# Hybrid attention layer: branch outputs kept transposed, values of two heads as 64-column tiles

### What does this kernel compute?

```python
o_a = dilated_mixture(qa, ka, va).reshape(B, S, WIDTH_A)
y_a = rmsnorm(o_a * jax.nn.silu(za), branch_norm_gain_a[layer])
...
o_lat = indexed_sparse_attention(qb, kb, ckv, iq, ik, iw)
o_b = jnp.einsum('bshc,hcd->bshd', o_lat, w_uv[layer]).reshape(B, S, WIDTH_B)
y_b = rmsnorm(o_b * jax.nn.silu(zb), branch_norm_gain_b[layer])
h = h + jnp.concatenate([y_a, y_b], axis=-1) @ w_out[layer]
return rmsnorm(h, final_norm_gain)
```

### What does the change do?

The values of branch A become the stationary operand, 64 columns of one head, and the probabilities stream. Two heads write partitions 0 to 63 and 64 to 127 of one PSUM bank, their matmuls alternating. The gates are divided by the softmax denominators and turned; the outputs are not turned. The product behind branch B's latent output is written the same way. The sum of squares is taken by a matmul of the squared, transposed outputs with a column of ones. Four buffers for turned probabilities replace two, and the order of scores, turns, values, masks and exponentials is changed to pairs. The pad of the values is gone.

```diff
-SCORES_J = {0: 12, 1: 13, 2: 14, 3: 15}
+SCORES_J = {0: 13, 1: 14, 2: 15}
...
-            c = head % GH * P
-            return psum[:, B_VALUES[head // GH], c:c + P]
+            lanes = slice(head % 2 * HD, head % 2 * HD + HD)
+            return psum[lanes, B_VA, head // 2 * P:(head // 2 + 1) * P]
...
-                for j in range(TA):
-                    ins = te.matmul(values_a(head), pt[head % 2][:, j * P:(j + 1) * P],
-                                    va[:, j, head * HD:head * HD + P], start=(j == 0), stop=(j == TA - 1))
-                ins.then_inc(s_pv, 1)
+                for j in range(TA):
...
+                    for head in (2 * p, 2 * p + 1):
+                        ins = te.matmul(values_a(head), va[:, j, head * HD:(head + 1) * HD],
+                                        pt[head % SM_A][:, j * P:(j + 1) * P], start=(j == 0), stop=(j == TA - 1))
...
+            def gate_turn(name, z, count):
+                pe.wait_ge(s_zs, count)
+                turn(name, [z[:, n * P:(n + 1) * P] for n in range(WIDTH // P)])
...
             pair_scores(0)
-            unit("V", 5, {3: lambda: key_turn(3), 7: query_turns})
-            p_turn(0)
-            pair_scores(1)
-            p_turn(1)
-            values(0)
-            pair_scores(2)
+            unit("V", 5, {2: lambda: key_turn(3), 3: lambda: pair_scores(1), 4: lambda: p_turn(0),
+                          6: lambda: p_turn(1), 7: lambda: pair_scores(2)})
+            query_turns()
+            pair_values(0)
...
             scores(9)
             p_turn(6)
-            values(5)
+            p_turn(7)
             scores(10)
-            p_turn(7)
             scores(11)
-            values(6)
-            values(7)
+            pair_values(3)
+            gate_turn(("za",), za, 1)
+            scores(12)
...
+            def y_sums(bank, tiles, squares):
+
+                pe.wait_ge(s_yss, squares)
+                for n in range(tiles):
+                    ins = te.matmul(psum[:, bank, 512 - 1:512], ysq[:, n, :], onecol[:, :], start=n == 0,
+                                    stop=n == tiles - 1)
+                ins.then_inc(s_ysum, 1)
...
-                    ins = te.matmul(psum[:, B_UV[gr], n * P:(n + 1) * P], olat[:, n * P:(n + 1) * P],
-                                    uv[:, c:c + P], start=True, stop=True)
+                    lanes = slice(n % 2 * HD, n % 2 * HD + HD)
+                    ins = te.matmul(psum[lanes, B_UV[gr], n // 2 * P:(n // 2 + 1) * P], uv[:, c:c + HD],
+                                    olat[:, n * P:(n + 1) * P], start=True, stop=True)
...
-            pe.wait_ge(s_ob, 2)
-            y_turn(("yb", 1), ob, (2, 3))
             out_part(1, 1, (4, 5))
-            pe.wait_ge(s_fv, freed(USE_AT[("yb", 1)])[1])
-            out_part(0, 1, (6, 7), s_pb)
+            pe.wait_ge(s_yl, 3)
+            out_part(0, 1, (6,))
+            y_sums(B_UV[1], HB // 2, 3)
+            out_part(0, 1, (7,), s_pb)
...
+            def divide_gate(z, first, exps_done):
+
+                heads = slice(first, first + HA)
+                dve.wait_ge(s_ex, exps_done)
                 step(v.reciprocal(rden[:, heads], denom[:, heads]))
...
+                z3 = z[:, :].rearrange("p (h d) -> p h d", d=HD)
+                v.tensor_tensor(z3, z3, rden[:, heads].unsqueeze(2).to_broadcast([P, HA, HD]), ALU.mult)\
+                    .then_inc(s_zs, 1)
+
+            def gate_a():
+
+                dve.wait_ge(s_pv, HA)
+                dve.wait_ge(s_fa, freed(USE_AT[("za",)])[0])
+                v.tensor_tensor(yaT[:, :, :].rearrange("p n q -> p (n q)"), psum[:, B_VA, :],
+                                zT[:, :, :].rearrange("p n q -> p (n q)"), ALU.mult).then_inc(s_on, 1)
...
             mask(10)
-            p_copy(7)
+            divide_gate(za, 0, HA)
             mask(11)
+            gate_a()
+            mask(12)
```

More of the change, by code:

```diff
@@ L88 @@
 LAG_B = 2
-SCORES_J = {0: 12, 1: 13, 2: 14, 3: 15}
+SCORES_J = {0: 13, 1: 14, 2: 15}
 UV_J = 2
 PART_A = ((), (0, 1), (), (2, 3), (), (4, 5), (), (), (6, 7))
-YA_J, YB_J = 4, 7
+YA_J, ZB_J, YB_J = 4, 0, 7
 USES = [(("iq",), "V"), (("ik", 0), "V"), (("ik", 1), "V"), (("ckv", 0), "A"), (("ckv", 1), "A"),
@@ L102 @@
 USES += [(("K", p, n), "A") for p in range(HA // 2) for n in range(2)]
-USES += [(("qb", 0), "V"), (("qb", 1), "V")]
 for _h in range(HA):
+    if _h == 2:
+        USES += [(("qb", 0), "V"), (("qb", 1), "V")]
     USES += [(("P", _h, 0), "A"), (("P", _h, 1), "V")]
+USES.append((("za",), "A"))
 for _g in range(2):
@@ L108 @@
         USES.append((("PB", _g, _j), "V"))
[L109 to L113, removed]
+        if (_g, _j) == (1, ZB_J):
+            USES.append((("zb",), "A"))
 USE_AT = {name: n for n, (name, _) in enumerate(USES)}
@@ L168, in hybrid_layer @@
         uk2 = sb("uk2", [P, 2 * HD])
-        uv = sb("uv", [P, WIDTH + HD])
+        uv = sb("uv", [P, WIDTH])
         cosd = sb("cosd", [P, T + 1, 2, HALF])
@@ L205, in hybrid_layer @@
         score = sb("score", [P, SEQ])
+        CAUS = cursor[0]
         caus = sb("caus", [P, SEQ])
+        onecol = sb("onecol", [P, 1])
         o = (cursor[0] + 63) // 64 * 64
@@ L224, in hybrid_layer @@
         sm = at("sm", [P, HB, SEQ], F32, U)
-        sm_a = [at("sm_a01", [P, 2, NKA], F32, W0 + 24 * K), at("sm_a23", [P, 2, NKA], F32, U + 24 * K)]
-        pt = [at("pt0", [P, NKA], F32, W0), at("pt1", [P, NKA], F32, W0 + 12 * K)]
+        pt = [at(f"pt{n}", [P, NKA], F32, W0 + (n // 2) * 3 * K + (n % 2) * 12 * K) for n in range(SM_A)]
         phi = at("phi", [P, NPB, WIDTH], F32R, U + 32 * K)
@@ L247, in hybrid_layer @@
         olat = at("olat", [P, WIDTH], F32, UT + 12 * K)
+        sm_a = [at("sm_a0", [P, NKA], F32, W0 + 24 * K), at("sm_a1", [P, NKA], F32, W0 + 27 * K),
+                at("sm_a2", [P, NKA], F32, CAUS), at("sm_a3", [P, NKA], F32, UT + 12 * K)]
+        ysq = at("ysq", [P, HA // 2, P], F32, UT + 8 * K)
+        zT = at("zT", [P, HB // 2, P], F32, UT + 10 * K)
         G = UT + 16 * K
@@ L253, in hybrid_layer @@
         ka = at("ka", [P, TA, WIDTH], F32, G)
-        va = at("va", [P, TA, WIDTH + HD], F32, G + 12 * K)
+        va = at("va", [P, TA, WIDTH], F32, G + 12 * K)
         qbst = at("qbst", [P, HB, P], F32R, G)
-        oa = at("oa", [P, WIDTH], F32, G + 4 * K)
-        ob = at("ob", [P, WIDTH], F32, G + 6 * K)
+        yaT = at("yaT", [P, HA // 2, P], F32, G + 4 * K)
+        ybT = at("ybT", [P, HB // 2, P], F32, G + 6 * K)
         h = at("h", [P, D], F32, G + 8 * K)
@@ L283, in hybrid_layer @@
         B_SUMS = 5
+        B_VA = 7
         B_VALUES = (6, 7)
@@ L390, in _ @@
                 load_w(n)
-            sp.dma_start(uv[:, 0:WIDTH], uv_in).then_inc(s_uv, 16)
+            sp.dma_start(uv[:, :], uv_in).then_inc(s_uv, 16)
             sp.wait_ge(s_tr, USE_AT[("kb", 1)] + 1)
@@ L419, in _ @@
             g.memset(neg_half[:, :], -0.5).then_inc(s_const, 1)
-            g.memset(uv[:, WIDTH:WIDTH + HD], 0.0).then_inc(s_const, 1)
+            g.memset(onecol[:, :], 1.0).then_inc(s_const, 1)
             pool.wait_ge(s_const, HALF + 4)
@@ L500, in _ @@
             pool.wait_ge(s_klo, KT)
-            g.memset(va[:, :, WIDTH:WIDTH + HD], 0.0).then_inc(s_padv, 1)
             pool.wait_ge(s_mi, 1)
@@ L721, in exps, with p_copy, queries_high @@
                 act.wait_ge(s_mk, i + 1)
-                v = sm_a[i % SM_A // 2][:, i % 2, :] if i < HA else sm[:, i - HA, :]
+                v = sm_a[i % SM_A][:, :] if i < HA else sm[:, i - HA, :]
                 a.activation(v, v, ACT.Exp, bias=shift[:, i:i + 1], scale=-1.0,
                              accum_out=denom[:, i:i + 1]).then_inc(s_ex, 1)
+            def p_copy(head):
+                if head >= SM_A:
+                    act.wait_ge(s_pv, head - SM_A + 1)
+                bank_copy(("P", head, 0), pt[head % SM_A][:, 0:512], tbank(("P", head, 0)))
+            def queries_high():
+                for n in range(2):
+                    part_high(("qb", n), (qbst[0:HD, 4 * n:4 * n + 4, :].rearrange("p h q -> p (h q)"),
+                                          tbank(("qb", n), slice(0, HD))))
             key_high(0)
@@ L732, in _ @@
             key_high(3)
-            for n in range(2):
-                part_high(("qb", n), (qbst[0:HD, 4 * n:4 * n + 4, :].rearrange("p h q -> p (h q)"),
-                                      tbank(("qb", n), slice(0, HD))))
-            evac("V", 5)
[L738 to L746, removed]
+            exps(2)
+            p_copy(0)
+            exps(3)
+            p_copy(1)
+            exps(4)
+            evac("V", 5)
+            queries_high()
+            exps(5)
             p_copy(2)
-            exps(4)
             p_copy(3)
-            exps(5)
             exps(6)
@@ L760, in _, with y_squares @@
             exps(11)
-            def y_squares(b, src):
-                a.activation(junk[:, :], src, ACT.Square, accum_out=ms_y[:, b:b + 1]).then_inc(s_yss, 1)
```

(185 more changed lines are left out.)

9 lines of the change are left out of this document (4 added, 5 removed).

### What did one profiled run look like?

The page is one execution under the profiler, slowest core; times in us unless marked ns, Lnnn a source line. Parts: engine busy times, 40 slices in busy tenths (PEclk is TensorE's granted clock), DMA queues, the critical chain, the costliest instruction groups (busy, mean ns, idle before and its releaser), DMA issues.

```text
span 213.9 us, 3330 instructions; the slowest of 8 cores (211.0 to 213.9 us)
## 1 busy us (share of the span) xinstructions
PE 193.9 (91%) x1122; PEld 166.1 (78%) x1122; DVE 156.1 (73%) x348; ACT 127.2 (59%) x263; POOL 126.9 (59%) x151
## 2 busy tenths in 40 slices
PE   0399999999999999989989999999999988999980
PEld 0299999999898888848768888868998867888650
DVE  3389998585579999999599999815756497445452
ACT  2599999176592968415644415796675679524132
POOL 2224440548728799997999928979970490770011
PEclk9999999999999999999999999999999999999995
DMA  4998897814721285496751640002641060000002
GB/s 82 229 320 282 243 299 228 224 41 71 205 71 49 50 189 160 80 234 203 201 191 24 217 155 2 0 0 79 230 142 48 0 179 20 0 0 3 0 0 98
DMA packets 13680, 25.91 MB, mean 121 GB/s; under 512 B 2272, under 2 KB 3424, under 8 KB 13664
## 3 DMA queue, kind: packets, MB, share of 16 engines
q1 hardware_dynamic: 13664, 25.70, 42.8%
HBM read 25.17 MB, written 0.52 MB: 120 GB/s over the span
## 4 chain that ended last, share of the span: by engine, by line
PE 39%; POOL 6%; DMA 4%; issue 3%; ACT 3%; DVE 3%; SPq 1%; POOLq 0%; DVEq 0%
PE psum L836 7%; PE psum L841 7%; PE psum L843 7%; PE psum L842 7%; POOL wlo L430 6%; PE psum L1035 5%; DMA wraw<-wrest 4%; PE psum L1001 2%; PE psum L1014 1%; PE psum L1015 1%; PE psum L1114 1%; ACT yhi L574 1%; DVE plo L1174 1%; DVE sm L1393 1%; ACT phi L574 1%
## 5 line engine op out<-in xcount | busy, mean ns | idle before, releaser
L430 POOL TENSOR_TENSOR wlo<-wraw,whi 128x512 fp32r<-128x512 f32 x56 | 70.9, 1292 | 11.5 <-ACT whi L564 8.5
L841 PE MATMUL psum<-whi,uhi 128*128 128x512 f32 (+1 forms) x128 | 51.1, 399 | 2.2 <-POOL wlo L430 2.1
L843 PE MATMUL psum<-whi,ulo 128*128 128x512 f32 (+1 forms) x128 | 49.0, 383 | 0.0
L842 PE MATMUL psum<-wlo,uhi 128*128 128x512 f32 (+1 forms) x128 | 49.0, 383 | 0.0
L1332 DVE TENSOR_SCALAR_CACHE_REDUCE hits<-score,cand 128x1024 uint8<-128x1024 f32 x31 | 39.6, 1278 | 1.0
L564 ACT ACTIVATE whi<-wraw 128x512 fp32r<-128x512 f32 (+1 forms) x46 | 26.3, 619 | 13.2 <-DMA wraw<-wrest 13.1
L841 PEld LDWEIGHTS psum<-whi,uhi 128*128 128x128 f32 x128 | 24.2, 189 | 9.6 <-POOL wlo L430 6.2
L843 PEld LDWEIGHTS psum<-whi,ulo 128*128 128x128 f32 x128 | 24.2, 189 | 4.0
L842 PEld LDWEIGHTS psum<-wlo,uhi 128*128 128x128 f32 x128 | 24.3, 190 | 3.2
L486 POOL TENSOR_TENSOR flo<-fraw,fhi 128x516 fp32r<-128x516 f32 x8 | 10.5, 1312 | 19.7 <-ACT fhi L601 19.7
L1174 DVE TENSOR_TENSOR plo<-psum,phi 128x512 fp32r<-128x512 f32 x16 | 10.9, 689 | 11.0 <-PE psum L843 7.6
(11 more groups left out here) (226 smaller groups left out, 447.3 us busy)
## 6 DMA issues: line engine op xcount, KB each, us to landing
wraw<-wrest SPq DMA_DIRECT2D x56, 256.0 KB, 3.6
xraw<-xt SPq DMA_DIRECT2D x7, 512.0 KB, 7.4
fraw<-wfirst SPq DMA_DIRECT2D x8, 258.0 KB, 5.7
wraw<-wkeys SPq DMA_DIRECT2D x6, 224.0 KB, 8.0
xraw<-xt SPq DMA_DIRECT2D x2, 256.0 KB, 5.6
caus<-caus SPq DMA_DIRECT2D x1, 512.0 KB, 5.7
h<-xrows SPq DMA_DIRECT2D x1, 512.0 KB, 4.7
fgain<-fgain SPq DMA_DIRECT2D x1, 512.0 KB, 4.9
```

The lines of the kernel that those rows point to most:

```text
L430: g.tensor_tensor(split_of(c, 1)[:, k, 0:CHUNK_W[c]], raw, hi, ALU.subtract).then_inc(s_wlo, 1)
L841: te.matmul(dst, xh, wh, start=first, stop=False, **kw)
L842: te.matmul(dst, xh, wl, start=False, stop=False, **kw)
L843: return te.matmul(dst, xl, wh, start=False, stop=last, **kw)
```

### How fast was the old version?

| what | us |
|---|---|
| time, median of 3 runs | 214.88 (214.51 to 215.61) |
| profiled execution | 215.78 |
| its span on the slowest core | 213.9 (all cores: 211.0 to 213.9) |
| TensorE busy | 193.9 (91%) |
| VectorE busy | 156.1 (73%) |
| ScalarE busy | 127.2 (59%) |
| GpSimd busy | 126.9 (59%) |

### What was expected?

TensorE was taken to set the pace from about 136 to 204 us; -4.5 - 0.7 + 1.3 - 0.5 + 1.7 = -2.7 us gave 212.2 us, range 209.2 to 215.4.

### What happened to the run time?

Run time stayed within half a per cent, up by 0.38%.

| | before | changed |
|---|---|---|
| time, median of 20 runs, us | 214.82 | 215.75 |
| ratio | | 1.0038 (95% interval 1.0026 to 1.0050) |
| busy TensorE / VectorE / ScalarE / GpSimd in the profile, us | 193.9 / 156.1 / 127.2 / 126.9 | 191.1 / 155.7 / 127.7 / 126.5 |

The changed kernel is slower by 0.4%, although TensorE is busy for 2.8 us less.

What follows compares the result with a forecast made beforehand.

Steps and rivals of the forecast that it cites:

- Two 64-column tiles run side by side: Values of branch A: two heads' matmuls overlap, 11.0 us becoming 5.5 us; with weight loads in the way, 4.5 us saved.
- Latent product: Product behind branch B's latent output: its 16 matmuls shrink the same way as the values, saving about 0.7 us.
- Turning gates instead of outputs: Turns on TensorE: turning the gates costs what turning the outputs did, so no term in the sum.
- Sums of squares: Sixteen new short matmuls behind full weight loads, partly in the tail: about 1.3 us added.
- Tail: End of the kernel: a turn and three small gate operations fall away, about 0.5 us saved.
- New waits: Before B's probabilities are turned: TensorE arrives 3 to 4 us earlier, masks, exponentials and gate work hold it; 1.7 us added.
- The way to the other side: Column tiles run one after the other, saving nothing there; sums and later masks are added, 216.5 us; chance of slower 0.17.

### Why was the prediction wrong?

The prediction was 212.2 us (209.2 to 215.4) and a chance of 0.68 for faster; the kernel takes 215.75 us, slower than the 214.82 us before. **The main cause of the measured outcome: the change takes 5.5 us off TensorE (values 10.75 to 5.92 us, latent product 1.81 to 1.18 us), and new waits of TensorE take 3.2 us back (1.83 to 5.04 us) and new matmuls for the sums of squares another 1.6 us; about 1.3 us more goes into TensorE's other steps, most of it time of the same waits that the profile does not name.** With a third PSUM bank for the turned probabilities and the gate work moved behind the masks, nothing else changed, the waits fell by 2.7 us to 2.3 us and the kernel took 213.11 us, 2.6 us less than the changed kernel and 0.85% faster than before. So the waits are shown as the cause by a run, and not only seen in the trace.

Step by step:

- Two 64-column tiles run side by side, 4.5 us saved: right. It was argued from pairs of 64-row matmuls, and the values fell by 4.83 us. With the two heads one after the other the values of a pair took 2.45 us instead of 1.46 us. The Trainium skill, page "TensorE: Matmul & The Clock Gate", section "Measured speedup vs the span model", has 2.38 times for three column tiles of 32 with 512 streaming columns. This case has two tiles of 64 with 128 streaming columns at 2.45 / 1.46 = 1.7 times.
- Latent product, 0.7 us saved: 0.63 us. Turning gates instead of outputs, no difference: 0.08 us more.
- Sums of squares, 1.3 us added: 1.62 us. With three quarters of them left out the stretch fell by 1.32 us, so nothing hides them. A one-column matmul is no cheap one: see the last section.
- Tail, 0.5 us saved besides: about 0.8 us. From the start of the second latent product to the last matmul it is 6.56 us before and 6.21 us after, although 0.81 us of sums came in; about 0.3 us of the saving is that product's own. The 0.8 us holds the old tail's wait of 0.25 us for the gated output and some 0.2 us of a turn that now stands earlier.
- **New waits, 1.7 us: this step failed; they came to 3.2 us.** It looked for them in one place, masks 10 to 12 with the gate work between them, because TensorE was to arrive at the turn of B's probabilities 3 to 4 us earlier. It did not: counted from the first scores of A it was free for that turn at 33.4 us, against 33.2 us before, since waits and moved work stood ahead of it. In that place the changed kernel names 0.69 us for the last exponential and 0.40 us for mask 12, where the kernel before named 0.80 us for mask 12, so the sum of new waits there is 0.3 us. The gate work does count: moving it took 1.07 us off the stretch. But the larger part was missed. The new order puts the turns of two heads back to back on two PSUM banks, and the second waits 0.46 to 0.62 us for ScalarE's copy of the first, three times. A third bank took these away, all but some 0.2 us each, and made the kernel 1.6 us faster. They come from this order, not from the time that the values save: with the values of the two heads one after the other, 2.45 us a pair, the same three waits still came to 1.8 us. Moving other work between the turns gave only 0.3 us of the stretch, since in two of three pairs the values, which need both heads, then waited for the second head's copies.
- Also missed, as means of the cores: a wait before the first head's turn for ScalarE's copy of a key tile (0.28 us, 0.55 us on the slowest core), the one for the low part of B's queries (0.33 us before, 0.75 us now), and the waits for the low part of B's probabilities (0.44 us before, 1.02 us now). With the third bank and the gate work moved they are still 0.51, 0.74 and 0.74 us, and no run set out to remove them.
- The way to the other side that was named, tiles that run one after the other and 216.5 us (its own terms, 214.88 - 0.7 + 1.3 - 0.5 + 1.7, give 216.7 us), is not what happened. The kernel was slower with its tiles fully side by side.

The Trainium skill, page "TensorEngine Tiling (Array Packing)", section "PSUM Bottleneck", warns that tiling speeds up TensorE but not the evacuation of PSUM, so that after a speedup of four times the copies may become the limit. The trace agrees in one half: the copies kept their 0.6 us on ScalarE and 0.42 us on VectorE, and the turns waited for ScalarE's. But ScalarE was busy for only 43.3 of 73.0 us, and the waits stayed when the tiles no longer ran side by side: it was the place of two turns on two banks, not the rate of the copies.

The 1.17 us by which all other TensorE steps grew are mostly the same waits. A turn's record lasts 0.27 us, but turns in a row start 0.11 us apart, and the profile counts idle time from the end of the record. The six turns of one head and the wait behind them take 161.63 - 160.19 = 1.44 us; six turns in a row take 6 x 0.109 = 0.65 us, so the wait costs 0.79 us where 0.62 us is named. With every step that ends in a named wait set against the usual step of the same form, the four waits before cost 2.5 us and the nine of the changed kernel 6.5 us (means of the cores): 4.0 us more, where 3.2 us is named. What stays open is the remaining 0.3 us, and why, with the third bank and the gate work moved, six gaps under 0.15 us each, three of them inside the turns of a pair and all too short to be named, cost 1.5 us (0.6 us for two gaps before); no run isolates them.

### What carries over to other kernels?

When the order on the limiting engine changes, count again what stood between the filling of a PSUM bank and its next use. Here two turns straight behind each other uncovered copies of 0.6 us, and the two PSUM banks that were enough for the old order were one too few for pairs; the shorter values had no part in it. If an operation needs two producers' results at once, covering the first producer's copy is half of it: with work moved between the two turns alone, the operation behind them waited 0.61 us instead. A third bank took most of the waits away without any new order. Keep work that has slack (gates) out of a chain that has none (mask, exponential, mask). And read a named wait on TensorE as a lower bound: compare the steps between starts.

### What did the runs show of the hardware that was not expected?

- A float32 matmul with one streaming column behind a full 128 x 128 weight load is as dear as one with 128 columns. Eight recorded ones in the changed kernel, TensorE in order of time:

```profile
181.29 0.95 PE L1114 MATMUL psum<-onecol,ysq 128*128 128x1 f32 x8
182.10 0.63 PE L851 MATMUL psum<-ident,sm 128*128 128x128 f32 x4
```

They take (182.10 - 181.29) / 8 = 0.10 us each on average, the 128-column values before the change 0.115 us. Between single records it is 0.112 us in both, behind the first one, so the columns make no difference. That the weight load sets this is likely, but no run separates it. The Trainium skill, page "TensorEngine Tiling (Array Packing)", section "Instruction Overhead", puts the fixed cost at about 60 cycles, and one column at the cost of 60; at 2.4 GHz, the clock granted here, that would be an estimate of 0.025 us. The rows show four times that for this form.

- Two heads on different column tiles, but one after the other, took 2.45 us a pair, less than the 2.76 us of full-width matmuls of the same count: 0.102 against 0.115 us each. Single records show where it comes from: within one head they start 0.109 us apart (0.112 us before), but around the change from one head to the other three pairs of records start 0.04 us apart or less, so even there a few matmuls of the two tiles ran side by side.
